# Waiting for pairs of chunks instead of all of them behind four sets of transposes

### What is the reference?

```python
# layer 0
h = _rmsnorm(x, mix_norm[0]); proj = h @ w_in          # f_logit is 8 columns of proj: the gate sums
x = x + mixer(...)
x = x + _swiglu(_rmsnorm(x, ffn_norm[0]), ffn_w_gate[0], ffn_w_up[0], ffn_w_down[0])
# layer 1
h = _rmsnorm(x, mix_norm[1])
xx = _token_shift(h) - h
xr, xw, xk, xv, xa, xg = [h + xx * mu[i] for i in range(6)]
r = xr @ w_r; k = xk @ w_k; v = xv @ w_v               # and small products of xw, xa, xg
...
x = x + _swiglu(_rmsnorm(x, ffn_norm[1]), ffn_w_gate[1], ffn_w_up[1], ffn_w_down[1])

def _swiglu(h, w_gate, w_up, w_down):
    return (jax.nn.silu(h @ w_gate) * (h @ w_up)) @ w_down
```

### What was edited?

The three `all_read` waits are taken out; `stack` and the first `gate_up` of a feed-forward wait for one bank (two chunks) at a time instead. The feed-forward's two token tiles swap PSUM banks 4 and 5, so that the first tile doesn't write a bank that still holds transposes, and the wait at its start covers the banks' uses ahead of the transposes only. In the time mix the first mixed input (for `rw_r`) is made by quarters of two chunks: shift, mix, rounding and remainder each, and the product waits by quarters. ScalarE rounds the first quarter ahead of the copy of the last transposes, VectorE makes the last two mixed quarters ahead of their remainders, and the remainder of weight tile 2 of `rw_r` moves behind all four quarters. The semaphore counts are adapted.

```diff
--- before.py
+++ after.py
@@ -805,7 +805,7 @@
                 pe.matmul(dst, hi, rest, start=False, stop=False, skip_group_check=True)
                 return head, pe.matmul(dst, lo, w, start=False, stop=stop, skip_group_check=True)
 
-            def product_tok(stage, lhs, unit, tile, ready=None):
+            def product_tok(stage, lhs, unit, tile, ready=None, quarter_ready=None):
 
 
                 for t in range(NT):
@@ -816,6 +816,8 @@
                     split(stage, tile + half)
                     for t in range(NT):
                         for k in range(4 * half, 4 * half + 4):
+                            if quarter_ready and t == k % 2 == 0:
+                                quarter_ready(k // 2)
                             head, mm = three(pb(stage, unit + t), [part[:, k, tokens(t)] for part in lhs], stage,
                                              tile + half, slice((k % 4) * 512, (k % 4 + 1) * 512),
                                              k == 0, k == KC - 1)
@@ -860,12 +862,14 @@
                         carry(mm)
                 filled(mm, stage, unit)
 
-            def stack(stage, w, m, parts):
+            def stack(stage, w, m, parts, turned=None):
 
                 claim(pe, stage, 0)
                 groups = P // m
                 for n in range(2 * KC):
                     k, g = n // 2, n % groups
+                    if turned and n % 4 == 0:
+                        was_read(pe, turned, k // 2)
                     mm = pe.matmul(pb(stage, 0)[g * m:(g + 1) * m, 0:T], w[:, k, :], parts[n % 2][:, k, :].bitcast(F32),
                                    start=(n < groups), stop=(n >= 2 * KC - groups), skip_group_check=True)
                     if n == 0:
@@ -918,14 +922,16 @@
 
                 before, count = EXPERTS_BEFORE[stage], EXPERTS_OF[stage]
 
-                def gate_up(e, j, rounds, t, warm, beside=None):
+                def gate_up(e, j, rounds, t, warm, beside=None, turned=None):
                     if warm:
                         pe.wait_ge(sem(f"hid{t}"), before + e)
                     for k in range(KC):
+                        if turned and k % 2 == 0:
+                            was_read(pe, turned, k // 2)
                         tile = gate_up_tile(j, k // 4)
                         if t == 0 and k % 4 == 0:
                             split(stage, tile, rounds)
-                        head, mm = three(ps[:, 4 + t, :], (hT_hi[:, k, tokens(t)], hT_lo[:, k, tokens(t)]),
+                        head, mm = three(ps[:, 5 - t, :], (hT_hi[:, k, tokens(t)], hT_lo[:, k, tokens(t)]),
                                          stage, tile, slice((k % 4) * 512, (k % 4 + 1) * 512), k == 0, k == KC - 1)
                         if k == 0:
                             carry(head)
@@ -966,7 +972,7 @@
                 def step(e, j, rounds=0, first=False, second=False):
 
                     warm = not first or before > 0
-                    gate_up(e, j, rounds, 0, warm)
+                    gate_up(e, j, rounds, 0, warm, turned=first and TURNED[stage])
                     if not first:
                         turn_hidden(e - 1, 1, warm)
                         down(e - 1, down_tile(j - 1), rounds, 0, second, False)
@@ -975,7 +981,8 @@
                     if not first:
                         down(e - 1, down_tile(j - 1), rounds, 1, second, False)
 
-                units = UNITS[{"moe": "moe", "ffn0": "r0T", "ffn1": "end"}[stage]]
+                TURNED = {"ffn0": "f0T", "ffn1": "f1T"}
+                units = UNITS[TURNED.get(stage, "moe")]
                 for b in range(BANKS):
                     moe = len(MOE) // MOE_BANKS if stage != "moe" and b >= BANKS - MOE_BANKS else 0
                     pe.wait_ge(sem(f"ps_read{b}"), units_in_bank(units, b) + moe)
@@ -1271,9 +1278,8 @@
             turn_tile("a0T", 0)
             pe.wait_ge(sem("a0_ready"), 1)
             turn_tile("a0T", 1)
-            all_read(pe, "a0T", 4)
             pe.wait_ge(sem("hy_params_in"), 64)
-            stack("f", b15[:, 768:1024].rearrange("p (k m) -> p k m", m=HEADS), HEADS, (hT_hi, hT_lo))
+            stack("f", b15[:, 768:1024].rearrange("p (k m) -> p k m", m=HEADS), HEADS, (hT_hi, hT_lo), turned="a0T")
             for u in range(5):
                 product_tok("hy_in", (hT_hi, hT_lo), 2 * u, 2 * u)
                 if u == 0:
@@ -1349,7 +1355,6 @@
             turn_tile("f0T", 0)
             pe.wait_ge(sem("f0_ready"), 1)
             turn_tile("f0T", 1)
-            all_read(pe, "f0T", 4)
             experts("ffn0")
             pe.wait_ge(sem("acc_read"), 4)
 
@@ -1357,16 +1362,19 @@
             turn_tile("r0T", 0)
             pe.wait_ge(sem("r0_ready"), 1)
             turn_tile("r0T", 1)
-            for n, stage in enumerate(("rw_r", "rw_k", "rw_v")):
+            for u in range(2):
+                product_tok("rw_r", (variant_hi[0], variant_lo[0]), 2 * u, 2 * u,
+                            quarter_ready=lambda q: pe.wait_ge(sem("variant_lo"), q + 1))
+            for n, stage in ((1, "rw_k"), (2, "rw_v")):
                 for u in range(2):
                     product_tok(stage, (variant_hi[n % 2], variant_lo[n % 2]), 2 * u, 2 * u,
-                                ready=lambda half: pe.wait_ge(sem("variant_lo"), 2 * n + half + 1))
+                                ready=lambda half: pe.wait_ge(sem("variant_lo"), 2 * n + half + 3))
             pe.wait_ge(sem("lora_in"), 64)
-            pe.wait_ge(sem("variant"), 8)
+            pe.wait_ge(sem("variant"), 10)
             small_product("lw", 0, pb("lw", 0)[0:64, 0:T], [(lora1[:, k, 0:64], variant[1][:, k, :]) for k in range(KC)])
-            pe.wait_ge(sem("variant"), 10)
+            pe.wait_ge(sem("variant"), 12)
             small_product("la", 0, pb("la", 0)[64:128, 0:T], [(lora1[:, k, 64:128], variant[0][:, k, :]) for k in range(KC)])
-            pe.wait_ge(sem("variant"), 12)
+            pe.wait_ge(sem("variant"), 14)
             small_product("lg", 0, pb("lg", 0)[:, 0:T], [(lora1[:, k, 128:256], variant[1][:, k, :]) for k in range(KC)])
             small_product("lg", 1, pb("lg", 1)[0:32, 0:T], [(lora1[:, k, 256:288], variant[1][:, k, :]) for k in range(KC)])
             pe.wait_ge(sem("lora_in"), 64)
@@ -1594,7 +1602,6 @@
             turn_tile("f1T", 0)
             pe.wait_ge(sem("f1_ready"), 1)
             turn_tile("f1T", 1)
-            all_read(pe, "f1T", 4)
             experts("ffn1")
 
 
@@ -1611,9 +1618,9 @@
                     full(act, stage, i)
                     step.read(fn(dst(i), pb(stage, i), func), stage, i)
 
-            def scaled_feat(stage, dst, gain):
-
-                for i in range(4):
+            def scaled_feat(stage, dst, gain, first, end):
+
+                for i in range(first, end):
                     full(act, stage, i)
                     for c in range(2):
                         ins = fn(dst[:, 2 * i + c, :], pb(stage, i)[:, c * T:(c + 1) * T], ACT.Copy,
@@ -1688,7 +1695,7 @@
 
                 def gated(e, t):
                     act.wait_ge(sem(f"gu_full{t}"), before + e + 1)
-                    fn(sg[:, t, :], ps[:, 4 + t, 0:F_E], ACT.Silu).then_inc(sem(f"sg{t}"), 1)
+                    fn(sg[:, t, :], ps[:, 5 - t, 0:F_E], ACT.Silu).then_inc(sem(f"sg{t}"), 1)
 
                 def hidden(e, t, warm=True):
 
@@ -1988,14 +1995,23 @@
             scaled_rows()
             root(1, 1)
             round_tile("rw_r", 2)
-            scaled_feat("r0T", hT, p2("mix_norm", 8, 8))
+            def round_quarter(q):
+                act.wait_ge(sem("variant"), q + 1)
+                at = slice(q * 512, (q + 1) * 512)
+                fn(rbuf(11)[:, at], buf(6)[:, at], ACT.Copy).then_inc(sem("variant_hi"), 1)
+
+            scaled_feat("r0T", hT, p2("mix_norm", 8, 8), 0, 3)
+            round_quarter(0)
+            scaled_feat("r0T", hT, p2("mix_norm", 8, 8), 3, 4)
+            for q in range(1, 4):
+                round_quarter(q)
+
             def round_variant(n):
                 for half in range(2):
-                    act.wait_ge(sem("variant"), 2 * n + half + 1)
+                    act.wait_ge(sem("variant"), 2 * n + half + 3)
                     at = slice(half * D, (half + 1) * D)
                     fn(rbuf(11 + n % 2)[:, at], buf(6 + n % 2)[:, at], ACT.Copy).then_inc(sem("variant_hi"), 1)
 
-            round_variant(0)
             for n, (stage, dst) in enumerate((("rw_r", r_tok), ("rw_k", k_hat), ("rw_v", v_rw))):
                 for i in range(4):
                     if i == 0 and n == 0:
@@ -2310,7 +2326,7 @@
 
                 def weighed(e, t):
                     dve.wait_ge(sem(f"sg{t}"), before + e + 1)
-                    stt(out=hid[:, t, :], in0=ps[:, 4 + t, F_E:2 * F_E], scalar=sml("one", 1), in1=sg[:, t, :],
+                    stt(out=hid[:, t, :], in0=ps[:, 5 - t, F_E:2 * F_E], scalar=sml("one", 1), in1=sg[:, t, :],
                         op0=M, op1=M).then_inc(sem(f"hid{t}"), 1)
 
```

(43 more changed lines are left out.)

### What does the profiler show before the change?

One profiled execution on the slowest core, in us unless ns is written; L12 is line 12 of the kernel. 1 busy time (PEld: TensorE's weight loads), 2 busy tenths in 40 slices (PEclk: granted clock), 3 DMA queues, 4 the chain that ended last, 5 costly groups with the idle time before them and its releaser, 6 DMA issues.

```text
span 1932.8 us, 29833 instructions
## 1 busy us (share of the span) xinstructions
PE 1763.3 (91%) x12438; PEld 1266.6 (66%) x12438; DVE 918.3 (48%) x1344; ACT 673.7 (35%) x950; POOL 500.0 (26%) x362
## 2 busy tenths in 40 slices
PE   5989999999769999999999778889997979969998
PEld 2889997787434444444444356668885748958887
DVE  4277622766732221221212467565446775764553
ACT  2455346542301111111211245453434343334342
POOL 1268887200123444444544100000000001400000
PEclk9989999999979999999999989989998989999999
DMA  8445552165699998989979623155543400024442
GB/s 353 174 153 180 191 185 77 45 234 211 242 427 423 417 382 333 385 317 392 371 308 390 267 90 131 66 190 196 192 178 145 180 22 25 4 88 153 178 179 100
DMA packets 64970, 414.41 MB, mean 214 GB/s; under 512 B 20612, under 2 KB 20628, under 8 KB 24528
## 3 DMA queue, kind: packets, MB, share of 16 engines
q0 software_dynamic: 37808, 218.05, 28.1%
q1 hardware_dynamic: 26624, 192.95, 26.8%
q10 hardware_dynamic: 416, 1.66, 0.2%
HBM read 550.99 MB, written 2.10 MB: 286 GB/s over the span
## 4 chain that ended last, share of the span: by engine, by line
PE 78%; DVE 10%; DMA 7%; issue 3%; ACT 2%; POOL 1%; DVEq 0%; POOLq 0%; ACTq 0%
PE ps L1063 12%; PE ps L804 10%; PE ps L805 10%; PE ps L806 10%; PE ps L1082 6%; PE ps L842 4%; PE ps L840 4%; PE ps L841 4%; PE ps L1096 3%; PE ps L858 3%; PE ps L1441 2%; PE ps L1049 1%; DMA ring<-in_moe_dn,arena 1%; DMA arena<-in_moe_dn,arena 1%; PE ps L1477 1%
## 5 line engine op out<-in xcount | busy, mean ns | idle before, releaser
L805 PE MATMUL ps<-ring_lo,arena_r 128*128 128x512 f32 x888 | 355.0, 400 | 0.0
L1063 PE MATMUL ps<-arena 128*32 128x512 f32 (+2 forms) x832 | 243.8, 600 | 8.3 <-DMA spare<-in_moe_gu,arena 4.0
L804 PE MATMUL ps<-arena_r 128*128 128x512 f32 x528 | 211.1, 400 | 9.7 <-DVE arena_r L2240 9.7
L842 PE MATMUL ps<-arena_r,ring_lo 128*128 128x256 f32 x768 | 218.1, 284 | 0.0
L806 PE MATMUL ps<-arena_r 128*128 128x512 f32 x528 | 207.4, 393 | 0.0
L1063 PE MATMUL ps<-ring,arena 128*32 128x512 f32 (+2 forms) x560 | 201.2, 600 | 3.6 <-DMA ring<-in_moe_gu,arena 0.8
L805 PEld LDWEIGHTS ps<-ring_lo,arena_r 128*128 128x128 f32 x888 | 171.1, 193 | 35.5
L2214 DVE TENSOR_TENSOR ring_lo<-ring,arena_r 128x2048 fp32r<-128x2048 f32 x66 | 150.8, 2292 | 77.4 <-ACT arena_r L1629 77.2
L1629 ACT ACTIVATE high<-ring 128x2048 fp32r<-128x2048 f32 x62 | 118.7, 1918 | 123.6 <-PE ps L840 65.6
L840 PE MATMUL ps<-arena_r,high 128*128 128x256 f32 x528 | 148.8, 282 | 3.0 <-DVE ring_lo L2214 1.4
L2586 DVE SCALAR_TENSOR_TENSOR arena<-ps,arena 128x256 f32<-128x256 f32 x38 | 18.4, 484 | 276.9 <-ACT arena L1753 276.9
(11 more groups left out here) (457 smaller groups left out, 3616.4 us busy)
## 6 DMA issues: line engine op xcount, KB each, us to landing
ring<-in_weights SPq DMA_DIRECT2D x183, 1024.0 KB, 4.8
arena<-in_ln POOLq DMA_DIRECT2D x2, 1024.0 KB, 7.2
arena<-in_lora POOLq DMA_DIRECT2D x1, 1152.0 KB, 5.4
arena<-in_x POOLq DMA_DIRECT2D x1, 1024.0 KB, 12.7
h_rows<-arena ACTq DMA_DIRECT2D x1, 1024.0 KB, 12.5
arena<-in_bands POOLq DMA_DIRECT2D x1, 1024.0 KB, 11.8
arena<-in_rw_kk_ka POOLq DMA_DIRECT2D x2, 512.0 KB, 7.3
arena<-in_rw_w0a POOLq DMA_DIRECT2D x1, 1024.0 KB, 4.9
```

The source lines that it names most:

```text
L804: head = pe.matmul(dst, hi, w, start=start, stop=False, skip_group_check=True)
L805: pe.matmul(dst, hi, rest, start=False, stop=False, skip_group_check=True)
L842: mm = pe.matmul(dst, rest, hi[:, k, :], start=False, stop=(k == count - 1))
L1063: mm = pe.matmul(pb("moe", mu("gu", i))[at, :], x_cols[:, k, at], gu_w[s % SETS][:, k * 512:(k + 1) * 512], start=(k == 0), stop=(k == KC ...
```

### What were the times without the change?

| | |
|---|---|
| median of 3 runs | 1936.1 us (1934.83 to 1937.62) |
| profiled execution | 1934.59 us, span 1932.8 us |
| mean granted TensorE clock | 0.962 |
| busy: TensorE / VectorE / ScalarE / GpSimd | 1763.3 / 918.3 / 673.7 / 500.0 us |
| the chain that ended last | TensorE 78%, VectorE 10%, DMA 7%, issue 3%, ScalarE 2% |

### What was predicted before the run?

The prediction took TensorE to bound the kernel, idle at four places; 2.6 + 3.1 + 3.1 + 4.0 = 12.8 us off 1936.1, with 1923.5 us predicted, range 1919.5 to 1929.0.

### Did it help?

Change in run time: -0.75%.

Over 14 runs of each in the same conditions, the kernel after the change takes 1924.98 us (1922.03 to 1931.16) and the one before 1939.85 us (1932.44 to 1944.71). The ratio is 0.9925, 95% interval 0.9914 to 0.9937: 14.5 us less (12.2 to 16.7), 0.75%. The profiled execution after took 1925.58 us, its span is 1923.8 us, 9.0 us less than that of before.

What follows compares the result with a forecast made beforehand.

Steps and rivals of the forecast that it cites:

- Gate sums: Ahead of the gate sums: starting behind the first pair brings TensorE forward 3.1 us, of which about 2.6 us are kept.
- First feed-forward: At its first products: starting behind the first pair of chunks instead of all four saves 3.1 us, all kept.
- Second feed-forward: Same claim as at the first: 3.1 us earlier, all kept, with products starting at the half clock, 0.43 us apart.
- Time mix: At its first product: start 4.4 us earlier, weight tile 3 may cost 0.5 us, so 4.0 us stay.
- the tile remainder of 2.29 us: In the wait ahead of the time mix's first product: VectorE's 2.29 us tile remainder no longer comes first.
- half of the 6.40 us behind it: Same wait: the rest (half a shift, four mixed chunks, half a rounding, half a remainder) is halved.
- The rival: Early products only fill half-clock time, and postponed remainders stall the time mix; little over 3 us stay, 1933 us.
- The rival's other half: In the time mix: VectorE's postponed tile remainders stall the second product; no separate size given.

### Why the prediction held, and where its terms were off

The forecast was 1923.5 us from 1936.1, by earlier starts of TensorE alone: 2.6 us at the gate sums, 3.1 at each feed-forward, 4.0 at the time mix, 12.8 us together (which from 1936.1 is 1923.3). Measured were 1924.98 us against 1939.85, 14.5 us less (12.2 to 16.7). That the time came within 1.5 us of the forecast is in part luck: the median of three runs that it started from lay 3.75 us below that of all fourteen, and 12.8 us off 1939.85 would be 1927.1. The saving was larger than forecast, and not all of it by the forecast's mechanism.

**The main cause**, which the forecast had right, is that TensorE no longer stands idle until all transposed chunks are split and mixed. Its waits ahead of the four places were 4.7, 4.6, 7.7 and 5.1 us and are 1.4, 1.0, 3.5 and 1.6. In the traces of the old kernel with one part of the change alone, only that part's stages got shorter, and by about as much as in the whole change: the gate sums' stage 140.4 us against 143.2, the feed-forwards' 195.05 against 198.4 and 195.49 against 201.5, the time mix's 271.8 against 275.1. Over all traces with and without the part, the mean differences are 2.8, 3.4 and 3.2 us, and 5.3 at the second feed-forward (three traces with the short wait), 14.7 together against 14.5 measured. The timed runs confirm the feed-forwards' part by itself (ratio 0.9958, 0.9941 to 0.9974); the time mix's part by itself gave 0.9990 (0.9969 to 1.0010), which doesn't tell it from nothing, and the gate sums' part was run once.

**Gate sums, 2.6 us forecast, 2.8 measured.** The start came 3.3 us earlier and the sums were stretched from 3.50 to 4.11 us by VectorE's pace: the forecast's step, that they end one pair of chunks behind VectorE. The single trace of before shows only 1.9, because there the clock happened to be up again before the products behind the sums; four other traces with the old wait have the stage 1.0 to 1.2 us longer.

**First feed-forward, 3.1 us forecast, 3.4 measured.** The term counted three pairs of VectorE at 1.03 us. The first product moved from 7.7 to 8.0 us behind the transposes' start to 4.2 to 4.4. Some tenths more probably come from the eight waits for PSUM banks at the start of a feed-forward, which in the old order came behind the last read; this is argued from the order in the code and wasn't tested. It fits the second feed-forward: in the old kernel VectorE ended at 1738.45 us (1734.33 + 4.12) and the first product began at 1739.08, 0.63 us later; with pairs it begins about 0.2 us behind the second of eight steps (1731.18 + 1.03, product at 1732.44). In every trace this feed-forward's products start at the half clock, so here the start is what counts.

**Second feed-forward, 3.1 us forecast, 6.0 measured in two traces and 3.8 in a third.** This is the step that failed. The forecast took it that both feed-forwards begin at the half clock in any case, and read the 0.43 us from product to product from rows of the time mix. The start came 3.5 us earlier (4.2 us behind the transposes' start instead of 7.7), and the clock did the rest. Before, it fell within the 5.1 us of idle time, and eleven or twelve products ran 0.43 us apart instead of 0.23, about 2.4 us in all. With 1.6 us of idle time it stayed at 1.00 in two of three traces. That the clock is worth this by itself was seen without any earlier start, in one trace: the kernel before, with 30 transposes of the identity in that idle time, had the stage at 199.0 us instead of 201.5. With such filler at the time mix as well, the two stages were 5.2 us shorter together (2.7 and 2.5), the timed ratio was 0.9973 (0.9959 to 0.9987), and the mean granted clock of a whole execution was higher in every timed run (0.964 to 0.967, before 0.958 to 0.963). The filler at the second feed-forward alone gave 1.0011 (0.9990 to 1.0031), where 0.9988 was expected, with no change in the mean granted clock (0.959 to 0.964, before 0.957 to 0.964). So the timed runs show what the clock is worth at the two places together and not at the second feed-forward by itself. In the third trace with the short wait, of the changed kernel with weight tile 3 of the time mix prepared earlier, the clock fell all the same, and the stage was 197.7 us.

**Time mix, 4.0 us forecast, 3.2 measured.** The start came 4.15 us earlier (4.4 forecast). The terms that the forecast named for it, the tile remainder of 2.29 us and half of the 6.40 us behind it, come to 5.5; it took 4.4 without giving the difference. Of the 1.3 us that are missing from 5.5, 0.9 is that VectorE's first shift has to wait for ScalarE's copy of the transposes: it starts 4.51 us behind the transposes' start, where the tile remainder started at 3.64. Two terms behind the start were off. On the better side, the clock rose after six products instead of twelve, about 1.2 us (6 x 0.19). That is against the one trace of before: the traces with the old time mix have twelve, six, fourteen and fourteen such products, those with the quarters six each time. On the worse side, the second quarter came 0.70 us late and the third 0.45 (start to start, beyond the pace), where the forecast had none, and weight tile 3 cost 1.04 us instead of 0.5. By the product that waits for tile 3, 3.1 us are left: 31.70 against 28.63 us behind the transposes' start. The cause of the tile's wait was shown: with its remainder made ahead of the second mixed input the wait went, and TensorE was 1.0 us earlier for the next 98 us. The stage was no shorter (272.6 us), since the clock was granted at 0.83 instead of 1.00 in 10 us behind the next long idle time. Two traces of kernels with the old time mix have the same 0.83 there, so it need not be a price of the earlier tile.

**The rival, that early products only fill time at the half clock and the clock rises no earlier,** did not come true. At the second feed-forward the clock didn't fall in two of three traces. At the time mix the first product at the full clock came 11.9 us behind the transposes' start in all three traces with quarters, and 15.3 to 18.4 us in the four with the old wait and no filler; at the first feed-forward 8.4 to 8.9 us against 11.1 to 12.1. The rival's other half, that VectorE's postponed tile remainders stall the time mix's second product, came true in small, with the 1.04 us of weight tile 3.

The Trainium skill bears on this with its page "TensorE: Matmul & The Clock Gate", Part 1: the array's clock has two levels, and which one holds depends on how busy TensorE has been of late. By that rule a shorter idle time ahead of a product can be worth more than its own length. The traces agree, with 0.50 and 1.00 as the levels and 0.43 and 0.23 us from product to product. The same section says that the watch on activity runs freely and isn't set off by the kernel's start, so the moment of the change varies with where the work falls. The traces agree with that too: at the second feed-forward the same transposes behind the same waits (2.3 and 0.4 us) kept the clock at 1.00 in six traces and let it fall in two.

What stays open is in what share of the executions the second feed-forward keeps its clock with the change; three traces can't say. How the 5.2 us of the filler at two places divide between them in most executions stays open too.

### What carries over to other kernels?

Ahead of a stage, see how much idle time of TensorE ends in a wait for all of an operand where the first products need a part of it, and let each product wait for its own part; look also at which waits stand behind the last one. Price it twice: by the earlier start, and by the granted clock in the rows behind the idle time, since a shorter pause can keep the clock or bring it back earlier. When the order on the engine that feeds TensorE changes, follow its postponed work to the product that needs it, and compare stages between traces, not spans, and more than two traces of a stage in which the clock moves.

### What did the runs show of the hardware?

- Idle-time work that nobody reads made the kernel faster: 118 transposes of the identity at two places, no wait removed, ratio 0.9973 (0.9959 to 0.9987).
- Pauses alone don't tell whether the clock falls. At the second feed-forward, behind pauses of 2.3 and 0.4 us, it stayed at 1.00 through the transposes in six traces (with and without the change), and in two it fell within them (0.85 over 2.6 us with weight tile 3 ahead, 0.86 over 2.8 us with the filler at two places). At the first feed-forward it fell within them in all eight, behind pauses of 2.3 and at most 0.4 us.
- Transposes alone can bring the clock back: with the filler at two places, where it had fallen, the 30 transposes of the identity did (granted clock 0.72 over their 4.7 us), and 22 products ran in the first 5 us behind them, as with the clock kept.
- The part of the program ahead of the change, the same in all eight kernels, ended between 1114.3 and 1120.8 us. This spread is as large as most effects sought here; it hides in the span and not in a stage.
- A stage varies by the clock too: with the old wait at the gate sums its stage took 142.3 us in one trace and 143.3 to 143.5 in four, by whether the clock was up again before the first product of three.
